# A DeltaNet, pooling and gated-MLP block on 8 cores: compact masks earlier, steps of the chain and their filler reordered, two gate slabs last

### What is the reference?

```python
h = rmsnorm(x, norm1_w)
proj = h @ w_in                      # q, k, v (4 heads of 128), z (gate), b, a, pool columns
o_a = gated_deltanet(...)            # below
o_b = multiscale_pool(...)           # windows 2, 4, 8, 16, then one 128x128 map per group
x = x + concat([o_a, o_b]) @ w_out
up = causal_dwconv(rmsnorm(x, norm2_w) @ w_up, ffn_conv_w) + ffn_conv_b
gate, val = split(up)
y = rmsnorm(x + (silu(gate) * val) @ w_down, final_norm_w)

# gated_deltanet, per head: q, k, v = silu(causal conv of width 4); q, k normalised
a_mat = strict_lower(kk * beta * gamma) + eye
u, w = solve(a_mat, [v * beta, k * beta * exp(G)])
for each chunk:                      # the sequential part
    v_new = u_c - w_c @ S
    o_c = qg_c @ S + aqk_c @ v_new
    S = S * gl_c + kd_c.T @ v_new
o = rmsnorm(o, onorm_w) * silu(z)
```

### What does the change do?

Only the order of work changes; the work is the same.

- POOL: `compact_masks` moves from behind `decays(0)` to ahead of the low part of slab 3, right behind xwn, and waits for its own last copy; `compact_l(0)` then waits for `gti_done` instead of the masks.
- `STEPS`: `chain0` stands ahead of `kT`. The filler behind `level3c` and `level4c` now stands ahead of the second chain step.
- Slabs: z 0, z 1, p 3, p 2 in pass 2, then p 1, p 0, z 2, z 3 in pass 3. The last pass spreads its 32 units over eleven levels where before they stood at the first six.
- DVE, from pass 1 on: the convolution taps of a level step are held until the next chain step is done.
- ACT: the silu of the z slabs moves from `level3c` of pass 3 to the end of `uw`, the last step of pass 3.

```diff
-SLABS += [("z", h) for h in range(HEADS)] + [("p", g) for g in reversed(range(PG))]
+SLABS += [("z", 0), ("z", 1)] + [("p", g) for g in reversed(range(PG))] + [("z", 2), ("z", 3)]
...
-PASS_END = [INDEX["k", 1, 1] + 1, INDEX["k", 2, 1] + 1, INDEX["k", 3, 1] + 1, INDEX["z", 3, 0] + 1, NG]
+PASS_END = [INDEX["k", 1, 1] + 1, INDEX["k", 2, 1] + 1, INDEX["k", 3, 1] + 1, INDEX["p", 2, 0] + 1, NG]
...
-    (6, 6, 6, 6, 4, 4, 0, 0, 0, 0, 0, 0),
+    (4, 4, 4, 2, 4, 2, 4, 2, 2, 2, 2, 0),
...
     if _step == "level1a":
-        STEPS += [("kT", None), (next(_chain), None), ("qk", None)]
+        STEPS += [(next(_chain), None), ("kT", None), ("qk", None)]
...
+    STEPS[-1] = (STEPS[-1][0], _n)
     if _step in TWO_CHAIN_STEPS:
         STEPS += [(next(_chain), None)]
-    STEPS[-1] = (STEPS[-1][0], _n)
...
 def compact_masks():
-                pool_.wait_ge(S["gti_done"], 1)
+                pool_.wait_ge(S["xwn_done"], 1)
...
+                pool_.wait_ge(S["masks_c"], 3 * QUADS)
...
 def compact_l(h):
-                if h:
-                    pool_.wait_ge(S["gti_done"], h + 1)
-                else:
-                    pool_.wait_ge(S["masks_c"], 3 * QUADS)
+                pool_.wait_ge(S["gti_done"], h + 1)
...
+            compact_masks()
             pool_.wait_ge(S["slab_lo_done"], 3)
             make_slab_lo(3)
             masked_beta(0)
             right_sides(0)
             decays(0)
-            compact_masks()
...
-                        if step == GATES_AT and h + 1 == HEADS:
-                            act.wait_ge(S["dense_evac"], INDEX["z", HEADS - 1, 0] + 1)
-                            act.activation(z_all[:, :, :], z_all[:, :, :], ACT.Silu).then_inc(S["z_silu"], 1)
-                            act.preload_act_table_set(LN_EXP_SET)
...
                             act.activation(parity(wT, odd), b3(bank((5, 4)[odd])), ACT.Copy).then_inc(S["w_evac"], 1)
+                        if step == GATES_AT and h + 1 == HEADS:
+                            act.wait_ge(S["dense_evac"], INDEX["z", HEADS - 1, 0] + 1)
+                            act.activation(z_all[:, :, :], z_all[:, :, :], ACT.Silu).then_inc(S["z_silu"], 1)
+                            act.preload_act_table_set(LN_EXP_SET)
...
                         if h + 1 < HEADS:
-                            conv_taps(dve, h + 1, TAPS.get(step, ""), taken)
+                            held = TAPS.get(step, "")
+                            if not h:
+                                conv_taps(dve, 1, held, taken)
+                                held = ""
...
                     elif step in CHAIN_STEPS and h:
                         chain(h - 1, step)
+
+                        conv_taps(dve, h + 1, held, taken)
+                        held = ""
...
-GATES_AT = "level3c"
+GATES_AT = "uw"
```

### What does the profiler show before the change?

How to read it: one execution, slowest core, us unless ns; L and a number is a source line. 1 busy time by engine, 2 the same in 40 slices (tenths; PEclk the granted TensorE clock), 3 DMA queues, 4 the chain that set the end, 5 groups by cost and what they waited for, 6 DMA issues and landing times.

```text
span 430.2 us, 8286 instructions; the slowest of 8 cores (422.5 to 430.2 us)
## 1 busy us (share of the span) xinstructions
PE 372.7 (87%) x3314; PEld 321.5 (75%) x3314; DVE 256.1 (60%) x570; ACT 175.7 (41%) x305; POOL 150.1 (35%) x179
## 2 busy tenths in 40 slices
PE   0899994979898979989969877799799999999992
PEld 0647773757786657877769866789799999999991
DVE  5997995676956775848559544443263434433433
ACT  1873373155611562311715205230365444454443
POOL 8022458652707232800031042000044554444550
PEclk9999998899999997999969989699999999999998
DMA  7931100102800031000022221059969999898201
GB/s 202 301 128 51 50 2 0 51 2 77 313 4 2 2 99 49 2 2 2 2 68 80 99 100 41 13 142 334 400 216 309 318 326 333 310 309 326 105 0 49
DMA packets 13029, 56.07 MB, mean 130 GB/s; under 512 B 1728, under 2 KB 3008, under 8 KB 9920
## 3 DMA queue, kind: packets, MB, share of 16 engines
q1 hardware_dynamic: 12704, 55.40, 37.7%
q10 hardware_dynamic: 288, 0.16, 0.2%
HBM read 55.03 MB, written 0.52 MB: 129 GB/s over the span
## 4 chain that ended last, share of the span: by engine, by line
PE 64%; DVE 18%; ACT 5%; issue 5%; DMA 4%; POOL 2%; SPq 0%; DVEq 0%; POOLq 0%; ACTq 0%
PE ps L1746 18%; PE ps L1442 15%; PE ps L1558 3%; DVE kv L409 3%; DMA big<-in_xT 3%; DVE rstd_row L974 2%; PE ps L1341 2%; PE ps L1343 2%; PE ps L1342 2%; PE ps L1459 2%; PE ps L1391 2%; PE ps L1528 2%; PE ps L1405 2%; PE ps L1398 2%; PE ps L1518 2%
## 5 line engine op out<-in xcount | busy, mean ns | idle before, releaser
L647 POOL TENSOR_TENSOR slab_lo<-ring,slab_hi 128x1024 fp32r<-128x1024 f32 x22 | 52.1, 2366 | 99.6 <-ACT slab_hi L887 99.6
L1746 PEld LDWEIGHTS ps<-kv,ring 128*128 128x128 f32 x704 | 82.1, 190 | 2.6 <-issue 0.8
L1746 PE MATMUL ps<-kv,ring 128*128 128x130 f32 x704 | 82.4, 275 | 0.6 <-DVE kv L1293 0.6
L1306 DVE SCALAR_TENSOR_TENSOR raw<-ps,cols,raw 128x128 f32<-128x128 f32 x88 | 30.9, 351 | 54.5 <-ACT raw L897 52.8
L1442 PE MATMUL ps<-xw_hi,slab_hi 128*128 128x512 f32 (+1 forms) x120 | 49.2, 410 | 0.0
L1442 PE MATMUL ps<-xw_lo,slab_hi 128*128 128x512 f32 (+1 forms) x120 | 48.7, 406 | 0.0
L1442 PE MATMUL ps<-xw_hi,slab_lo 128*128 128x512 f32 (+1 forms) x120 | 47.8, 399 | 0.0
L547 POOL TENSOR_TENSOR gam<-gam,beta_m 128x256 f32<-128x256 f32 x16 | 13.2, 857 | 66.4 <-ACT gam L752 66.4
L897 ACT ACTIVATE raw<-ps,cols 128x128 f32<-128x128 f32 x44 | 20.1, 457 | 34.6 <-PE ps L1746 34.6
L409 DVE SCALAR_TENSOR_TENSOR kv<-raw,cols,kv 128x1023 f32<-128x1023 f32 (+2 forms) x24 | 33.9, 1412 | 0.4
L1442 PE MATMUL ps<-xwn,stage 128*128 128x146 f32 x176 | 27.1, 303 | 2.3 <-DMA stage<-in_w_in 2.3
(11 more groups left out here) (291 smaller groups left out, 767.9 us busy)
## 6 DMA issues: line engine op xcount, KB each, us to landing
ring<-in_w_up SPq DMA_DIRECT2D x22, 1024.0 KB, 7.0
ring<-in_w_down SPq DMA_DIRECT2D x22, 512.0 KB, 8.0
stage<-in_w_in SPq DMA_DIRECT2D x20, 512.0 KB, 3.6
big<-in_xT SPq DMA_DIRECT2D x8, 512.0 KB, 12.5
big<-in_w_out SPq DMA_DIRECT2D x1, 2560.0 KB, 13.1
big<-in_w_out SPq DMA_DIRECT2D x1, 1536.0 KB, 9.1
xwn<-in_xT SPq DMA_DIRECT2D x1, 520.0 KB, 3.8
inv_rhs<-in_final_norm_w SPq DMA_DIRECT2D x1, 512.0 KB, 23.6
```

What stands on the lines that cost most here:

```text
L647: pool_.tensor_tensor(down_lo[:, g % 2, :], ring_down(g), down_hi[:, g % 2, :].bitcast(F32), ALU.subtract)\
L1306: dve.scalar_tensor_tensor(y, bank(up_bank(g, e))[:, LEAD - tap:WIN - tap], cols[:, c + LEAD - tap:c + LEAD - tap + 1], y, ALU.mult, ALU.add)\
L1746: last = pe.matmul(bank(up_bank(g, e))[:, 0:WIN], ring_up(g)[:, e, k, :], h2[:, k, :], start=(k == 0), stop=(k == KT - 1))
```

### How long did it take before?

| what | value |
|---|---|
| runs | 428.79, 428.80, 430.25 us; median 428.8 |
| profiled execution | 432.07 us; its slowest core spans 430.2 us, the others 422.5 to 427.3 |
| start-up, pass 0, pass 1, pass 2, pass 3, tail and MLP start at | 0, 75.1, 129.5, 188.5, 243.3, 286.6 and 312.3 us |
| ends of the MLP's products | 423 us |
| PE busy | 87% of the span; DVE 60%, ACT 41%, POOL 35% |

### What was expected?

PE bounds the kernel, with its waits and the half clock behind them from 60 to 312 us. Terms -3.0 - 4.3 - 3.7 - 8.0 + 5.2 = -13.8 us, less 1.2, give 428.8 - 12.6 = 416 us; range 408 to 425.

### Faster or slower?

Faster: a run takes 2.5% less time than it did.

| | before | after |
|---|---|---|
| median of 8 runs | 429.24 us | 418.47 us |
| ratio, 95% interval | | 0.9745, [0.9728, 0.9762] |
| profiled execution | 432.07 us | 417.65 us |
| spans of the cores in it | 422.5 to 430.2 us | 412.5 to 415.7 us |

The account below looks back on a forecast made before the run.

Parts of the forecast that it names:

- Masks: Start of pass 0: without the mask copies ahead of it, compact_l starts earlier; gain 3.0 us (2.0 to 3.5).
- the sum: All terms added against the profiled execution: -13.8 us on the slowest core.
- In passes 1 and 2 most of it is not kept: chain0 ahead of kT saves up to 1.0 us per pass; later waits for DVE take most of it back there.
- Filler and taps: Passes 1 and 2: filler ahead of the second chain step, taps behind v_new; gains 4.3 and 3.7 us.
- v_new follows at once instead of behind two q taps: Pass 1, DVE: v_new comes right after the widening and its operands, without two q taps of some 0.7 us each.
- I take no fall: Pass 1: each wait is shorter than pass 0's 1.84 us, so PE's clock stays up; 2.5 us of clock gained.
- The last pass: Pass 3: 5 us of PE waits for 10, and 3.0 of 4.5 us of clock back; gain 8.0 us (3 to 11).
- The silu: Tail: silu and two table loads delay L850, PE waits 3.2 us, plus 2.0 of clock; loss 5.2 us (3.2 to 6.6).
- the allowance for the slowest core: 1.2 us taken off the gain, since the profiled core was unlucky with its clock and others have less to give back.
- passes 1 and 2 gave nothing back to the clock: Rival: longer waits at decay_win and level5a make PE's clock fall in passes 1 and 2; about 423 us, chance 0.17.
- it stayed up in the last pass: Rival: no clock fall in the last pass nor the tail; 411 us or a little under, chance 0.12.
- nothing was slower: Rival: thin filler keeps the clock low from pass 3 to the output products; 432 us, chance 0.04.

Follow-up runs that it names:

- e2: The changed kernel with the compact masks back behind decays(0); 422.0 us, ratio to before 0.9796.
- e11: The kernel before with only the filler moved ahead of the second chain step; 423.2 us, ratio to before 0.9861.
- e7: The changed kernel with chain0 behind kT again; 421.9 us, ratio to before 0.9783.
- e6: The changed kernel with only the filler back behind the second chain step, taps still held; 425.1 us, ratio to before 0.9857.
- e5: The changed kernel with only the taps back ahead of the chain step, filler left as changed; 418.8 us, ratio to before 0.9706.
- e1: The changed kernel with the silu of z moved behind norm_o(0); 413.1 us.
- e3: The changed kernel with the whole last pass as before: slabs, FILL row and silu of z at level3c; 417.0 and 417.6 us, ratio to before 0.9687.
- e8: The changed kernel with slab order and FILL row of the last pass as before, silu of z still at the end of uw; 422.0 us, ratio to before 0.9786.
- e9: The same kernel as e1, measured again: the change with the silu of z behind norm_o(0); 412.4 us, ratio to before 0.961.

### Why was the prediction right, point by point?

**Masks: right.** 3.0 us forecast, 3.1 by the trace of core 2 (2.7 on the median core), 3.5 by undoing it (e2). That DVE is hardly slowed is right too: its two-operand product beside the copies, L950, took 1.22 us as before, and from the start of L987 to that of L1020 (L989 and L1022 before) DVE took 6.14 us for 5.88. It is POOL that was held, 1.08 and 1.19 us for copies of 0.3 and 0.2 to 0.55. One detail failed: I had the clock low behind the shorter wait as well. On core 2 it stayed at 1.00 (windows above), on four of eight cores it fell at pass 0's start, where it had fallen on all. This doesn't explain why pass 0 is 1.1 us shorter, a gain that the sum has at nothing: e11 has the masks in their old place and the clock down at pass 0's start on all cores, and its pass 0 takes 53.3 us as well, and e2 gives only 0.4 us back. The length goes by how many low stretches the core has in pass 0, one at its start and one around the wait for sumsq_k, at 89 to 96 us: in before, the change, e2 and e11 a core with both takes 53.9 to 55.2 us and one with a single one 53.0 to 54.1. Five cores have both before, one in the change, two in e2 and one in e11. Why they became fewer stays open.

**chain0: the step "In passes 1 and 2 most of it is not kept" failed.** I let the microsecond be eaten by later waits for DVE and ACT; e7 shows that it is kept in each pass, 3.4 us in all by the times, 3.7 by the passes, where I had about 1.6 for the three passes. The waits that were to eat it are as long with chain0 late (e7) as in the change, in pass 1 0.7 us at sumsq_k, 0.6 at decay_win and 1.3 at the transposed operands: DVE and ACT came forward with PE.

**Filler and taps: the sum is right, its parts less so.** 4.3 and 3.7 us forecast for passes 1 and 2, 3.7 and 4.3 measured. That the sum comes out is in part luck, since two errors offset: chain0, put at next to nothing here, gives 0.9 and 1.4 us (e7), and the filler 3.3 and 2.4 (e6), while holding the taps costs 0.8 us in pass 1 and gives 0.6 in pass 2 (e5). The new waits came where they were put: decay_win 0.59 us (0.75 forecast), sumsq_k 0.67 (0.7), chain5c 0.23 (0.3), level5a 0.57 (1.1). But I credited "v_new follows at once instead of behind two q taps" as part of the gain, and with the filler in front of the wait it is none (e5): the time that v_new gains, sumsq_k, decay_win and level5a lose. What carries these passes is the filler (e6, e11), and more than half of its worth is the clock. "I take no fall" came true, but its ground was thin: beside the wait of 1.84 us behind which the clock stayed up, core 2's pass 0 has one of 1.95 us before L1459, at 95.14, and from 95.5 to 98.9 us the granted clock is 0.50, a stretch that the earlier trace rows leaves out, as it does the one at the pass's start.

**The last pass: right on the core that was read.** 8.0 us forecast, 7.6 measured there, with waits of 0.6 at vT_even, 0.8 at chain4a and 1.7 at chain5c (0.8, 0.8 and 1.8 forecast). The clock fell once, as taken. The level of the waits was read too high on both sides: PE was idle for 8.4 us before and 3.6 after, not 10 and 5, so 4.8 us of wait for 5, and its busy time fell from 34.9 to 32.1 us, 2.9 for the 3.0 of the clock. The median core gained 4.9 us.

**The silu: right.** 5.2 us forecast, 5.0 measured: 3.1 of wait, in the row that was named, and 1.9 behind it, of which a low stretch of 3.4 us at half clock can be at most 1.7; 4.4 to 6 by the runs that undo it (e1, e3 with e8, e9). Of the Trainium skill ("ScalarE: Activation LUTs", What ACT_TABLE_LOAD costs) the load of 1.28 us agrees again; the squares start 1.30 us after the second load does, so the drain of 1.38 us doesn't show here either.

**The term that was mis-sized is the allowance for the slowest core.** Core 2's span fell by 14.6 us, near the 13.8 forecast; the time fell by 10.8, not 12.6. I had taken 1.2 us off because the profiled core was unlucky with its clock. The medians of the cores tell what it should have been: they fell from 425.5 to 414.1, by 11.4 us. Nearly all of the difference is pass 3, 43.3 us on core 2 and 40.1 on the median core before, 35.6 and 35.2 after; a gain read from the core with the longest slab wait (2.3 us, 0.6 to 1.7 on the others) and the only one with two low stretches there was 2.7 us too large. The executions that were profiled tell the same from outside: that of before is 2.8 us above its median run and that of the change 0.8 below, which is the whole way from 10.8 us to the 14.4 between the two. Taken off the sum in place of the 1.2 us, 13.8 becomes 11.1 and the forecast 428.8 - 11.1 = 417.7, where 418.5 was measured.

The rivals: passes 1 and 2 gave nothing back to the clock; it stayed up in the last pass on three of eight cores, but in the tail on none; nothing was slower.

### What carries over to other kernels?

Read a serial wait together with the clock behind it, and then look for independent work queued behind the waiting instruction: putting that filler in front is worth the wait and the slow stretch, here 6 us for one moved line, while reordering the engine that is late (the taps) only moved the waits. A step moved off a hidden place must be costed with all that it brings, here two table loads, and its place decided by what is queued behind it on each engine; one norm further down the same silu cost nothing. And of several cores the profile shows one: price a change on the median core as well, since the slowest one's bad luck is counted as gain.

### What did the runs show of the hardware that had not been expected?

The wait that takes the clock down can be short, and it is not the same on every core, though the waits of the cores in these places agree to 0.1 us. In pass 3 of the change PE waits 1.7 us at chain5c on all eight; the clock fell on five of them (on four in e9), and the pass took 34.0 us where it stayed up and 35.2 to 35.7 where it fell.

The length of the wait alone doesn't tell how often. The number of cores on which the clock fell around such a wait:

| wait of PE, us | where | cores at half clock |
|---|---|---|
| 1.7 | chain5c, pass 1 of e5 | 0 of 8 |
| 1.7 | chain5c, pass 1 of e11 | 3 of 8 |
| 1.7 | chain5c, pass 3 of the change; of e9 | 5 of 8; 4 of 8 |
| 2.0 | chain5c, pass 2 of e5 | 7 of 8 |
| 2.1 | chain5c, pass 1 of e6 | 7 of 8 |
| 2.2 | chain5c, pass 3 of e6 | 3 of 8 |
| 2.7 | start of pass 0 of the change | 4 of 8 |
| 3.1 | L1553, tail of the change | 8 of 8 |

What else decides wasn't tried. A stretch that doesn't come in one place can be longer in the next: on cores 6 and 7 of the change, where the clock stayed up in pass 3, the low stretch around the tail's wait is of 6.8 us instead of 3.4 and the tail takes 31.9 us instead of 30.8; on core 1 it stayed up as well and the tail is 30.8.
